# Inverse roots of the norms in a hybrid DeltaNet block: a GpSimd power in place of ScalarE's logarithm and exponential

## Chip, cores and metric

The kernel runs on the 8 cores of one Trainium2 chip. All cores run the same program on their own 128 of 1024 latent tokens (and repeat the scans over the others); there is no communication between them. The metric is the device time of the slowest core in microseconds (us).

## What is computed

One trunk layer over 256 context and 1024 latent tokens of width 1024. Cut to the norms that matter here:

```python
def rmsnorm(u, gain):
    u32 = u.astype(jnp.float32)
    y = u32 * lax.rsqrt(jnp.mean(u32 * u32, axis=-1, keepdims=True) + EPS)
    return (y * gain.astype(jnp.float32)).astype(u.dtype)

# sub-layer 1: two token mixers on one input
    o = delta_rule_chunked(q, k, v, g, beta)          # 8 heads of 128, two directions
    o = rmsnorm(o, onorm) * jax.nn.silu(z)            # head norms
    ...
    mix = (g_dn * (y_dn @ w_branch_dn) + g_lru * (y_lru @ w_branch_lru)) @ w_out
    h = h + m_x[2] * rmsnorm(mix, g_post_mix)         # first norm of the last stage
# sub-layer 2: GeGLU with a 3x3 depthwise convolution
    u = modulate(rmsnorm(h, g_pre_ffn), ...)          # second norm of the last stage
    f = gelu(ffn_dwconv(f_gate) + b) * f_val
    h = h + m_x[5] * rmsnorm(f @ w_down, g_post_ffn)  # row norm at the end
```

## The kernel before

Five phases follow each other, each a block in which every engine has its own instruction list and waits on semaphores; between phases stands a barrier. They are the norm and modulation of the input, the projections, the RG-LRU, the deltanet, and the merge with the FFN. The change touches the last two.

**Deltanet.** Four pairs of heads, four rounds a pair (ROUNDS = 16): context, two rounds over the other tokens, and the round with the core's own tokens (`own`). A round is a window of 12 substeps. In each substep every engine issues, in this order, its part of up to four matrix inversions that are in flight for the next two rounds, and then its part of the serial steps over the state, at substeps 0, 4 and 8 and the few behind each. So the order of work is written out by hand, and is the same list of substeps on all engines. An inversion goes through 18 steps: GpSimd subtracts the identity (`unit`) and forms the low part of A (`low_a`, step 6), ScalarE forms the decays by Exp and copies (`tt`, `ut`) out of PSUM, VectorE masks (`xs`), TensorE multiplies; the low part is read by TensorE at step 16. In the serial steps ScalarE makes the new values (`new_values`, L1943) out of TensorE's products.

The outputs `o` of a pair (4 tiles of 128x128: two heads, two chunks) are normalised in the first round of the next pair, rounds 4, 8 and 12, by `finish` on VectorE: squares at substep 2, their sums `oss` (128x4) at 3, the product of `o` and the inverse roots `ors` at 7 (L1858), and the last product with gain and gate at 9 (L1861). TensorE transposes `o` at substep 8 (`head_rows`, L1668). The inverse roots are ScalarE's, `head_norm` at substep 5: exp(-0.5 ln(oss / 128 + eps)), two activations (L1955, L1957). Ln and Exp get a table load each. After the last round the same steps follow for the last pair.

**Merge and FFN.** The first norm needs sums over the channels, which lie over partitions: ScalarE squares, TensorE multiplies by ones into `ps_s`, ScalarE forms the inverse roots of 128x256 (`inverse_rms`, L2368 and L2370), VectorE scales (L2247) and adds the residual. VectorE meanwhile builds eight diagonals (L2241) for the gains. The second norm is the same on the new residual stream, with L2258 as its consumer. Then the FFN runs over 32 tiles, and at the end ScalarE squares the two halves of the result rows with an accumulator (L2424), adds the two sums (L2427) and forms Ln and Exp of one column (L2429, L2431); VectorE scales the rows, adds the residual and the output is stored.

Of the kernel before, what the change touches and what calls it, by code (L numbers as in the profile page):

```python
# [25 lines left out]
ALU = mybir.AluOpType  # L26
ACT = mybir.ActivationFunctionType
AX_X = mybir.AxisListType.X

P = 128  # L30
D = 1024
KT = D // P
# [5 lines left out]
OWN = OUT + 2 * GRID_W  # L38
T = N_CTX + SEQ
HEADS = 8  # L40
PAIRS = HEADS // 2
# [7 lines left out]
EPS = 1e-6  # L49
# [115 lines left out]
def norm_and_modulate(nc, sh, io):  # L165

    with ExitStack() as ctx:
        sb = lambda n, s, d=F32: ctx.enter_context(nc.sbuf_tensor(n, s, d))
# [6 lines left out]
        rs = sb("a_rs", [P, UN])  # L175
# [96 lines left out]
        def _(e):  # L272
            e.memset(sh.eps[:, 0:1], EPS).then_inc(eps_ok, 1)
            e.memset(sh.eps[:, 1:2], P * EPS).then_inc(eps_ok, 1)
            for k in range(1, KT):

                e.wait_ge(sq_ok, k + 1)
                wait(e, acc_ok, k - 1)
                e.tensor_tensor(acc[:], acc[:], sq[:, k % 2], ALU.add).then_inc(acc_ok, 1)
# [1042 lines left out]
def deltanet(nc, sh, io):  # L1322
# [4 lines left out]
    with ExitStack() as ctx:  # L1327
# [123 lines left out]
        def _(e):  # L1451
# [56 lines left out]
            def window(rnd):  # L1508
                for i in range(SUBSTEPS):
                    j = step_part(i, 0)  # L1510
                    if rnd >= 0 and j is not None and j < len(steps(rnd)) and not is_last(rnd, j):
                        key_decay(rnd, j)
                    for inverted, half, k in inversions(rnd, i):
                        invert(inverted, half, k)
                    if own(rnd) and i == STEP_AT[1] + 1 and 0 <= rnd < ROUNDS - 1:

                        e.wait_ge(qs_ps, 2 * pair(rnd) + 2)
                        e.wait_ge(end_ok, (SLOTS + 1) * (pair(rnd) + 1))
                        e.memset(st[:], 0.0).then_inc(st_ok, 1)

            for half in (1, 0):
                differences(0, half)
            for rnd in range(-2, ROUNDS):
                window(rnd)

        @block.tensor
# [161 lines left out]
        def _(e):  # L1688
# [159 lines left out]
            def finish(p, i):  # L1848
# [4 lines left out]
                if i == 3:  # L1853
                    e.wait_ge(osq_ok, 2 * p + 1)
                    e.tensor_reduce(oss[:], osq[:], AX_X, ALU.add).then_inc(osq_ok, 1)
                if i == 7:
                    e.wait_ge(oex, p + 1)
                    e.tensor_tensor(of_o, of_o, ors[:].unsqueeze(2).broadcast_to([P, 4, P]), ALU.mult).then_inc(orow, 1)  # L1858
# [31 lines left out]
        def _(e):  # L1890
# [61 lines left out]

            def head_norm(p):
                e.wait_ge(osq_ok, 2 * p + 2)
                e.activation(ors[:], oss[:], ACT.Ln, bias=sh.eps[:, 0:1], scale=1.0 / P).then_inc(oln, 1)  # L1955
                e.wait_ge(oln, p + 1)
                e.activation(ors[:], ors[:], ACT.Exp, scale=-0.5).then_inc(oex, 1)  # L1957

            def window(rnd):
                for i in range(SUBSTEPS):  # L1960
                    for inverted, half, k in inversions(rnd, i):
                        invert(inverted, half, k)
                    if rnd >= 0:
# [3 lines left out]
                        if j is not None and j < len(steps(rnd)) and swap_place(rnd, j):  # L1967
                            swapped_in(rnd, j)
                    if rnd > 0 and rnd % ROUNDS_PER_PAIR == 0 and i == 5:
                        head_norm(pair(rnd) - 1)  # L1970

# [8 lines left out]
            for rnd in range(-2, ROUNDS):  # L1980
                window(rnd)
            head_norm(PAIRS - 1)


def merge_and_ffn(nc, sh, io, out):


    with ExitStack() as ctx:
# [122 lines left out]
        @block.gpsimd  # L2111
        def _(e):
            e.memset(wide[:], 0.0).then_inc(zero, 1)
            e.memset(img[:], 0.0).then_inc(zero, 1)

        @block.tensor
# [87 lines left out]
        def _(e):  # L2204
# [32 lines left out]


            for k in range(KT):
                wait(e, gain_ps, k - 1)  # L2240
                e.tensor_scalar(diag[:, k % 2], sh.ident, sh.post_ffn[:, k:k + 1], None, ALU.mult).then_inc(diag_ok, 1)  # L2241

            e.wait_ge(rs_ok, 1)
            e.wait_ge(x_in, 16)
# [7 lines left out]


            e.wait_ge(rs_ok, 2)
            scalar = lambda i: sh.core[:, C_WIN + i:C_WIN + i + 1]
# [52 lines left out]
            for n in range(MERGE, len(JOBS)):  # L2308
# [5 lines left out]
                if kind == "val":  # L2314
# [5 lines left out]
                    if t == FF_TILES - 1:  # L2320
                        product(t)

            e.wait_ge(frs_ok, 1)
            e.wait_ge(gain_ok, 2)
# [11 lines left out]
        def _(e):  # L2336
# [28 lines left out]

            def inverse_rms(norm):
                e.wait_ge(ss_mm, KT * norm + KT)
                e.activation(rs[:, norm], ps_s[:, OWN * norm:OWN * norm + OWN], ACT.Ln, bias=sh.eps[:, 0:1], scale=1.0 / D).then_inc(ln_ok, 1)  # L2368
                e.wait_ge(ln_ok, norm + 1)
                e.activation(rs[:, norm], rs[:, norm], ACT.Exp, scale=-0.5).then_inc(rs_ok, 1)  # L2370

            inverse_rms(0)
            for half in range(2):
                e.wait_ge(gain_ps, 4 * half + 4)
                e.activation(gain[:, 512 * half:512 * half + 512], ps_g[half][:], ACT.Copy).then_inc(gain_ok, 1)
            for k in range(KT):
                e.wait_ge(h_ok, k + 1)
                wait(e, ss_mm, KT + k - 1)
                e.activation(sq[:, k % 2], hs[:, k], ACT.Square).then_inc(sq_ok, 1)
            inverse_rms(1)  # L2380
            e.wait_ge(zero, 2)
# [44 lines left out]

            e.activation(fss[:, 2:3], fss[:, 0:1], ACT.Identity, bias=fss[:, 1:2]).then_inc(fln_ok, 1)  # L2427
            e.wait_ge(fln_ok, 1)
            e.activation(fss[:, 3:4], fss[:, 2:3], ACT.Ln, bias=sh.eps[:, 0:1], scale=1.0 / D).then_inc(fln_ok, 1)  # L2429
            e.wait_ge(fln_ok, 2)  # L2430
            e.activation(fss[:, 3:4], fss[:, 3:4], ACT.Exp, scale=-0.5).then_inc(frs_ok, 1)  # L2431


def build(nc, io, out):
    sh = Shared()
    with ExitStack() as ctx:
# [19 lines left out]
        sh.ident, sh.ones = sh.consts[:, 0], sh.consts[:, 1]  # L2456
        sh.eps = sb("eps", [P, 2])
        per_token = lambda n: sb(n, [P, NCH, 16])
# [131 lines left out]
```

## Time and profile before

| | |
|---|---|
| time, median of 3 runs (lowest to highest) | 1626.32 us (1624.51 to 1630.09) |
| time of the profiled execution | 1625.84 us |
| its span, slowest core (all cores 1610.4 to 1624.0) | 1624.0 us |
| mean granted TensorE clock of the cores | 0.929 to 0.937 |
| TensorE busy, of the span | 1404.2 us, 86% |
| VectorE busy | 1068.7 us, 66% |
| ScalarE busy | 887.5 us, 55% |
| GpSimd busy | 190.3 us, 12% |
| the deltanet, from the first decays to the last product | about 779 to 1290 us |
| merge and FFN | about 1291 us to the end |

The span runs from the first to the last instruction of a core; some 2 us of launch lie around it. Busy shares are means over phases with quite different limits, so the stretches around each norm are read by themselves. A granted clock of 1.00 is 2.4 GHz, 0.50 is 1.2 GHz.

### The profile page before, as it was taken

The numbers are of one execution on the slowest core, as the hardware profiler recorded it, in microseconds if no ns is written. First come the engines' busy times: TensorE is split into PE (matmuls) and PEld (weight loads), VectorE is DVE, ScalarE is ACT, GpSimd is POOL, SyncE is SP. The second block draws the span as 40 slices with busy tenths as digits, with TensorE's granted clock in tenths as the row PEclk, the third lists the DMA queues.
The fourth block names the chain that finished last, engine by engine and source line by source line (L and its number), as shares of the span: only waits on it lengthen the run. The fifth ranks groups of instructions, "written<-read, shape, count | busy, mean of one in ns | idle before, by whom it ended". The sixth has DMA issues, their size and how long they took to land. (4 is left out here: it accounts for less than half of the span.)

```text
span 1624.0 us, 25312 instructions; the slowest of 8 cores (1610.4 to 1624.0 us)
## 1 busy us (share of the span) xinstructions
PE 1404.2 (86%) x9740; PEld 1288.9 (79%) x9740; DVE 1068.7 (66%) x1939; ACT 887.5 (55%) x1498; POOL 190.3 (12%) x256
## 2 busy tenths in 40 slices
PE   2569999999879999971499999999999689699997
PEld 1269999999878888860499989989989588588885
DVE  2627777777744988885367766767756555776664
ACT  4415565555536889984266666666666335622222
POOL 0000000000000000000334333334233100000000
PEclk9879999999979999995599998999989799799999
DMA  8333444444242222201531004014010184077672
GB/s 257 117 109 107 159 159 159 159 160 148 83 155 78 72 83 91 81 17 24 177 101 55 13 14 137 12 29 121 17 48 1 49 301 156 31 236 259 241 250 112
DMA packets 70760, 185.96 MB, mean 115 GB/s; under 512 B 12576, under 2 KB 35760, under 8 KB 67440
## 3 DMA queue, kind: packets, MB, share of 16 engines
q1 hardware_dynamic: 59744, 158.00, 30.3%
q10 hardware_dynamic: 10896, 26.33, 4.5%
q8 instruction: 79, 1.29, 0.3%
q14 instruction: 41, 0.34, 0.1%
HBM read 162.72 MB, written 21.58 MB: 113 GB/s over the span
## 5 line engine op out<-in xcount | busy, mean ns | idle before, releaser
L456 PE MATMUL p_ps_d<-u_hi,p_w_hi 128*128 128x396 f32 (+3 forms) x672 | 209.4, 312 | 32.5 <-DVE p_w_lo L323 32.5
L456 PE MATMUL p_ps_d<-u_hi,p_w_lo 128*128 128x396 f32 (+3 forms) x672 | 207.6, 309 | 0.0
L456 PE MATMUL p_ps_d<-u_lo,p_w_hi 128*128 128x396 f32 (+3 forms) x672 | 206.8, 308 | 0.0
L1731 DVE TENSOR_TENSOR d_xs<-d_ps_x,d_level 128x512 fp32r<-128x512 f32 (+1 forms) x192 | 118.3, 650 | 78.9 <-PE d_ps_x L1573 78.6
L1904 ACT ACTIVATE d_tt<-d_ps_x 128x512 fp32r<-128x512 f32 (+1 forms) x192 | 110.3, 574 | 88.0 <-PE d_ps_x L1585 87.4
L456 PEld LDWEIGHTS p_ps_d<-u_hi,p_w_hi 128*128 128x128 f32 x672 | 127.3, 189 | 32.9 <-DVE p_w_lo L323 32.5
L999 PE MATMUL l_ps_d<-u_hi,l_w_hi 128*128 128x256 f32 (+3 forms) x448 | 141.3, 315 | 11.9 <-DVE l_w_lo L323 11.9
L999 PE MATMUL l_ps_d<-u_hi,l_w_lo 128*128 128x256 f32 (+3 forms) x448 | 135.4, 302 | 0.0
L999 PE MATMUL l_ps_d<-u_lo,l_w_hi 128*128 128x256 f32 (+3 forms) x448 | 134.9, 301 | 0.0
L1585 PE MATMUL d_ps_x<-d_xs,d_ut 128*128 128x256 f32 x720 | 124.0, 293 | 9.7 <-DVE d_xs L1731 9.7
L456 PEld LDWEIGHTS p_ps_d<-u_hi,p_w_lo 128*128 128x128 f32 x672 | 127.6, 190 | 0.2
L456 PEld LDWEIGHTS p_ps_d<-u_lo,p_w_hi 128*128 128x128 f32 x672 | 127.3, 189 | 0.0
L1588 PE MATMUL d_ps_u<-d_ut,d_xs 128*128 128x128 f32 x720 | 117.5, 285 | 0.0
L1573 PE MATMUL d_ps_x<-d_tt,d_ah 128*128 128x256 f32 x720 | 111.0, 295 | 6.1 <-ACT d_tt L1904 4.9
L1585 PEld LDWEIGHTS d_ps_x<-d_xs,d_ut 128*128 128x128 f32 x720 | 103.6, 201 | 13.2 <-DVE d_xs L1731 12.5
L2171 PE MATMUL m_ps_g<-m_yd,m_w_hi 128*128 128x256 f32 x512 | 104.2, 294 | 10.2 <-DVE m_yd L2207 10.2
L1916 ACT ACTIVATE d_ut<-d_ps_u 128x512 fp32r<-128x512 f32 (+1 forms) x192 | 111.0, 578 | 2.5 <-PE d_ps_u L1588 2.5
L1573 PEld LDWEIGHTS d_ps_x<-d_tt,d_ah 128*128 128x128 f32 x720 | 99.4, 202 | 8.1 <-ACT d_tt L1904 6.6
L1588 PEld LDWEIGHTS d_ps_u<-d_ut,d_xs 128*128 128x128 f32 x720 | 101.2, 201 | 0.0
L323 DVE TENSOR_TENSOR p_w_lo<-p_raw,p_w_hi 128x1024 fp32r<-128x1024 f32 x33 | 40.4, 1224 | 86.1 <-ACT p_w_hi L316 86.1
L999 PEld LDWEIGHTS l_ps_d<-u_hi,l_w_hi 128*128 128x128 f32 x448 | 85.3, 190 | 13.5 <-DVE l_w_lo L323 12.0
L2171 PEld LDWEIGHTS m_ps_g<-m_yd,m_w_hi 128*128 128x128 f32 x512 | 84.2, 195 | 12.4 <-issue 7.6
(314 smaller groups left out, 3430.3 us busy)
## 6 DMA issues: line engine op xcount, KB each, us to landing
m_raw<-in_w_up SPq DMA_DIRECT2D x43, 512.0 KB, 5.8
p_raw<-in_w_in SPq DMA_DIRECT2D x32, 512.0 KB, 4.5
p_ada_w<-in_w_ada SPq DMA_DIRECT2D x16, 1024.0 KB, 5.9
l_raw<-in_w_in SPq DMA_DIRECT2D x32, 512.0 KB, 3.9
merge_raw<-in_w_up SPq DMA_DIRECT2D x21, 512.0 KB, 5.9
m_raw<-in_w_down SPq DMA_DIRECT2D x20, 512.0 KB, 3.7
a_ada_w<-in_w_ada SPq DMA_DIRECT2D x8, 1024.0 KB, 15.9
d_rbt<-decay_scratch SPq DMA_DIRECT2D x60, 128.0 KB, 4.2
```

The costliest lines, as they stand in the source:

```text
L323: e.tensor_tensor(w.lo[:, slot], w.raw[:, raw], w.hi[:, slot].bitcast(F32), ALU.subtract).then_inc(w.lo_ok[slot], 1)
L456: mm = e.matmul(ps_d[no % 3][:, 0:width], wt[:, slot, k, :], u[:, k, c0:c0 + width], start=(i == 0), stop=(i == 3 * KT - 1))
L999: mm = e.matmul(ps_d[no % 4][:, 0:width], wt[:, slot, k, :], u[:, k, c0:c0 + width], start=(i == 0), stop=(i == 3 * KT - 1))
L1573: mm = e.matmul(of4(ps_x[place_of(rnd, half)])[:, x:wide(x, n)], ah[place_of(rnd, half)][:, x], tt[place_of(rnd, half)][:, x:wide(x, n)], ...
L1585: mm = e.matmul(of4(ps_x[place_of(rnd, half)])[:, x:wide(x, n)], ut[place_of(rnd, half)][:, x], xs[place_of(rnd, half)][:, x:wide(x, n)], ...
L1588: mm = e.matmul(q(ps_u[place_of(rnd, half)], x), xs[place_of(rnd, half)][:, x], ut[place_of(rnd, half)][:, x], start=True, stop=True)
L1731: e.tensor_tensor(by_two(xs[place_of(rnd, half)], n), by_two(of4(ps_x[place_of(rnd, half)]), n), spread(level_mask[:, s:s + n // 2, l, :]) ...
L1904: e.activation(tt[place_of(rnd, half)][:, 0:n], of4(ps_x[place_of(rnd, half)])[:, 0:n], ACT.Copy).then_inc(tt_ok[half], 1)
L1916: e.activation(ut[place_of(rnd, half)][:, 0:n], of4(ps_u[place_of(rnd, half)])[:, 0:n], ACT.Copy).then_inc(ut_ok[half], 1)
L2171: mm = e.matmul(ps_g[t % 2][:, 0:OWN], wt[:, slot, k], part_of_v[:, k], start=(k == 0 and m == 0), stop=(k == KT - 1 and m == 2))
```

## The change

A third column of the small constant tile `eps` holds -0.5. Each inverse root is formed in two steps by other engines: VectorE writes the mean plus epsilon (multiply and add in one instruction), and GpSimd raises it to the power -0.5 in place (a two-operand instruction whose second operand is the constant, broadcast). In the deltanet VectorE's step stands at substep 4 and GpSimd's at substep 5. In the last stage the first mean stands behind the diagonals on VectorE. At the end the addition of the two halves moves to VectorE too. Names: PE is TensorE, DVE VectorE, ACT ScalarE, POOL GpSimd.

```diff
@@ norm_and_modulate, vector
             e.memset(sh.eps[:, 1:2], P * EPS).then_inc(eps_ok, 1)
+            e.memset(sh.eps[:, 2:3], -0.5).then_inc(eps_ok, 1)
@@ deltanet, gpsimd
                         e.memset(st[:], 0.0).then_inc(st_ok, 1)
+                    if rnd > 0 and rnd % ROUNDS_PER_PAIR == 0 and i == 5:
+                        head_norm(pair(rnd) - 1)
+
+            def head_norm(p):
+                e.wait_ge(oln, p + 1)
+                e.tensor_tensor(ors[:], ors[:], sh.eps[:, 2:3].broadcast_to([P, 4]), ALU.pow).then_inc(oex, 1)
...
             for rnd in range(-2, ROUNDS):
                 window(rnd)
+            head_norm(PAIRS - 1)
@@ deltanet, vector, finish
                     e.tensor_reduce(oss[:], osq[:], AX_X, ALU.add).then_inc(osq_ok, 1)
+                if i == 4:
+                    e.wait_ge(osq_ok, 2 * p + 2)
+                    e.tensor_scalar(ors[:], oss[:], 1.0 / P, EPS, ALU.mult, ALU.add).then_inc(oln, 1)
@@ deltanet, scalar
-            def head_norm(p):
-                e.wait_ge(osq_ok, 2 * p + 2)
-                e.activation(ors[:], oss[:], ACT.Ln, bias=sh.eps[:, 0:1], scale=1.0 / P).then_inc(oln, 1)
-                e.wait_ge(oln, p + 1)
-                e.activation(ors[:], ors[:], ACT.Exp, scale=-0.5).then_inc(oex, 1)
...
-                    if rnd > 0 and rnd % ROUNDS_PER_PAIR == 0 and i == 5:
-                        head_norm(pair(rnd) - 1)
...
-            head_norm(PAIRS - 1)
@@ merge_and_ffn, gpsimd
             e.memset(img[:], 0.0).then_inc(zero, 1)
+            for norm in range(2):
+                e.wait_ge(ln_ok, norm + 1)
+                e.tensor_tensor(rs[:, norm], rs[:, norm], sh.eps[:, 2:3].broadcast_to([P, OWN]), ALU.pow).then_inc(rs_ok, 1)
+            e.wait_ge(fln_ok, 2)
+            e.tensor_tensor(fss[:, 3:4], fss[:, 3:4], sh.eps[:, 2:3], ALU.pow).then_inc(frs_ok, 1)
@@ merge_and_ffn, vector
+            def mean_square(norm):
+                e.wait_ge(ss_mm, KT * norm + KT)
+                e.tensor_scalar(rs[:, norm], ps_s[:, OWN * norm:OWN * norm + OWN], 1.0 / D, EPS, ALU.mult, ALU.add).then_inc(ln_ok, 1)
+
             for k in range(KT):
                 wait(e, gain_ps, k - 1)
                 e.tensor_scalar(diag[:, k % 2], sh.ident, sh.post_ffn[:, k:k + 1], None, ALU.mult).then_inc(diag_ok, 1)
 
+            mean_square(0)
             e.wait_ge(rs_ok, 1)
...
+            mean_square(1)
             e.wait_ge(rs_ok, 2)
...
+            e.wait_ge(fss_ok, 2)
+            e.tensor_tensor(fss[:, 2:3], fss[:, 0:1], fss[:, 1:2], ALU.add).then_inc(fln_ok, 1)
+            e.wait_ge(fln_ok, 1)
+            e.tensor_scalar(fss[:, 3:4], fss[:, 2:3], 1.0 / D, EPS, ALU.mult, ALU.add).then_inc(fln_ok, 1)
             e.wait_ge(frs_ok, 1)
@@ merge_and_ffn, scalar
-            def inverse_rms(norm):
-                e.wait_ge(ss_mm, KT * norm + KT)
-                e.activation(rs[:, norm], ps_s[:, OWN * norm:OWN * norm + OWN], ACT.Ln, bias=sh.eps[:, 0:1], scale=1.0 / D).then_inc(ln_ok, 1)
-                e.wait_ge(ln_ok, norm + 1)
-                e.activation(rs[:, norm], rs[:, norm], ACT.Exp, scale=-0.5).then_inc(rs_ok, 1)
-
-            inverse_rms(0)
...
-            inverse_rms(1)
...
-            e.activation(fss[:, 2:3], fss[:, 0:1], ACT.Identity, bias=fss[:, 1:2]).then_inc(fln_ok, 1)
-            e.wait_ge(fln_ok, 1)
-            e.activation(fss[:, 3:4], fss[:, 2:3], ACT.Ln, bias=sh.eps[:, 0:1], scale=1.0 / D).then_inc(fln_ok, 1)
-            e.wait_ge(fln_ok, 2)
-            e.activation(fss[:, 3:4], fss[:, 3:4], ACT.Exp, scale=-0.5).then_inc(frs_ok, 1)
@@ build
-        sh.eps = sb("eps", [P, 2])
+        sh.eps = sb("eps", [P, 3])
```

## Rows read from the trace of the kernel before

**Rows 1.** The profile page, its first line: the span and its core.

```profile
span 1624.0 us, 25312 instructions; the slowest of 8 cores (1610.4 to 1624.0 us)
```

**Rows 2.** Timeline, ScalarE, round 4: start, duration, engine, line, operation [idle before <-releaser].

```profile
962.25 1.14 ACT L1943 ACTIVATE d_vn<-d_ps_s,beta 128x128 f32<-128x128 f32 x4 [0.18 <-PE d_ps_s L1646]
963.41 1.28 ACT L1955 ACT_TABLE_LOAD   x1
...
965.02 1.28 ACT L1957 ACT_TABLE_LOAD   x1
...
966.43 0.61 ACT L1894 ACTIVATE d_dec<-d_dec 128x512 f32<-128x512 f32 x1
```

**Rows 3.** Timeline, VectorE, round 4.

```profile
962.67 1.02 DVE L1731 TENSOR_TENSOR d_xs<-d_ps_x,d_level 128x512 fp32r<-128x512 f32 x2 [1.40 <-PE d_ps_x L1573]
967.08 1.12 DVE L1709 SCALAR_TENSOR_TENSOR d_at<-d_ps_x,neg_beta,d_dec 128x128 f32<-128x128 f32 x4 [3.38 <-ACT d_dec L1894]
...
969.15 0.95 DVE L1858 TENSOR_TENSOR d_o<-d_o,d_ors 128x512 f32<-128x512 f32 x1
```

**Rows 4.** Timeline, TensorE, round 4.

```profile
967.58 1.21 PE L1573 MATMUL d_ps_x<-d_tt,d_ah 128*128 128x256 f32 x6 [1.56 <-ACT d_tt L1904]
970.15 1.12 PE L1668 MATMUL d_ps_o<-consts,d_o 128*128 128x128 f32 x4 [1.37 <-DVE d_o L1858]
```

**Rows 5.** Timeline, ScalarE: the new values around round 0's end, and of round 5.

```profile
851.37 1.14 ACT L1943 ACTIVATE d_vn<-d_ps_s,beta 128x128 f32<-128x128 f32 x4 [0.18 <-PE d_ps_s L1646]
...
867.30 1.15 ACT L1943 ACTIVATE d_vn<-d_ps_s,beta 128x128 f32<-128x128 f32 x4 [0.73 <-PE d_ps_s L1646]
...
986.78 1.15 ACT L1943 ACTIVATE d_vn<-d_ps_s,beta 128x128 f32<-128x128 f32 x4 [0.63 <-PE d_ps_s L1646]
```

**Rows 6.** Windows: us, busy us (instructions) of five engines, TensorE clock, DMA share, GB/s.

```profile
855.00:860.00 5.00, 4.66 (x38) 4.26 (x36) 2.46 (x6) 3.55 (x9) 4.84 (x8) 1.00 0.46 105
...
965.00:970.00 5.00, 2.15 (x16) 1.71 (x14) 2.92 (x9) 3.95 (x9) 1.72 (x2) 0.95 0.00 0
970.00:975.00 5.00, 4.85 (x23) 4.85 (x24) 2.36 (x5) 2.44 (x6) 4.27 (x7) 0.50 0.07 12
...
980.00:985.00 5.00, 5.00 (x34) 5.00 (x32) 2.80 (x9) 2.35 (x5) 0.48 (x1) 0.68 0.96 363
```

**Rows 7.** Timeline, VectorE, round 0.

```profile
855.65 1.02 DVE L1731 TENSOR_TENSOR d_xs<-d_ps_x,d_level 128x512 fp32r<-128x512 f32 x2 [0.43 <-PE d_ps_x L1573]
...
859.38 0.69 DVE L1737 TENSOR_TENSOR d_xs<-d_ps_x,d_twice 128x512 fp32r<-128x512 f32 x1 [2.11 <-PE d_ps_x L1598]
```

**Rows 8.** Timeline, GpSimd, round 4.

```profile
949.88 0.74 POOL L1462 TENSOR_TENSOR d_at<-d_at,consts 128x256 f32<-128x256 f32 x1 [6.70 <-DVE d_at L1709]
...
954.15 0.73 POOL L1488 TENSOR_TENSOR d_al<-d_at,d_ah 128x256 fp32r<-128x256 f32 x1 [0.95 <-ACT d_ah L1923]
968.28 1.27 POOL L1462 TENSOR_TENSOR d_at<-d_at,consts 128x512 f32<-128x512 f32 x1 [13.40 <-DVE d_at L1709]
```

**Rows 9.** Groups of VectorE by line and form: busy us, mean ns | idle before.

```profile
L625 DVE TENSOR_TENSOR m_ada<-p_ps_x,par 128x4 f32<-128x4 f32 x8 | 1.3, 163 | 0.9 <-PE p_ps_x L492 0.2
```

**Rows 10.** Timeline, VectorE, the head norm behind the last round.

```profile
1284.32 0.69 DVE L1855 TENSOR_REDUCE d_oss<-d_osq 128x4 f32<-128x512 f32 x1
1286.88 0.69 DVE L1858 TENSOR_TENSOR d_o<-d_o,d_ors 128x512 f32<-128x512 f32 x1 [1.88 <-ACT d_ors L1957]
```

**Rows 11.** Timeline, VectorE and TensorE, the two norms of the last stage.

```profile
1383.93 0.88 DVE L2247 SCALAR_TENSOR_TENSOR m_hs<-m_hs,v_post_mix,m_rs 128x256 f32<-128x256 f32 x2 [0.37 <-ACT m_rs L2370]
...
1394.71 1.27 DVE L2258 SCALAR_TENSOR_TENSOR m_yl<-m_hs,v_pre_ffn,m_rs 128x256 f32<-128x256 f32 x3 [4.85 <-ACT m_rs L2370]
...
1385.64 6.27 PE L2135 MATMUL m_ps_s<-m_sq,consts 128*128 128x256 f32 x16 [1.54 <-ACT m_sq L2379]
```

**Rows 12.** Timeline, ScalarE and VectorE, the row norm at the end.

```profile
1614.63 0.20 ACT L2424 ACTIVATION_READ_ACCUMULATOR m_x<-m_ps_d 128x1 f32 x1
...
1618.32 1.41 DVE L2328 SCALAR_TENSOR_TENSOR m_x<-m_ps_d,m_fss,m_gain 128x512 f32<-128x512 f32 x2 [8.08 <-ACT m_fss L2431]
```

## Prediction, made before the changed kernel was run

> **What bounds the kernel now.** The page comes first: one execution with a span of 1624.0 us on the slowest core [rows 1]. No single engine is full over the whole of it, so each of the places that the change touches has to be read by itself. There are seven in time: three head norms inside the deltanet rounds, one behind the last round, two norms of the last stage and one row norm at the very end. For each I asked the timeline of ScalarE what the norm costs there, and then the timelines of the other engines who stands still meanwhile.
>
> *The three head norms in the rounds.* ScalarE ends its new values at 963.39 (962.25 + 1.14) and comes to the decays of the next round only at 966.43; two table loads of 1.28 us each and two short activations lie between, 3.04 us in all [rows 2]. While they run VectorE stands 3.38 us for the decays [rows 3], and TensorE 1.56 us for a copy of ScalarE and then 1.37 us for the scaled heads [rows 4]. That is not the whole price. Round 0 is the twin of rounds 4, 8 and 12: the same products, steps and inversions, but no pair behind it whose heads are to be normalised. From its second new values to the first of the next round it takes 867.30 - 851.37 = 15.93 us; round 4 takes 986.78 - 962.25 = 24.53 us for the same work [rows 2, 5]. The windows say where the other 5.56 us go: the granted TensorE clock is 1.00 (2.4 GHz) in the twin and still 0.95 from 965 to 970, 0.50 (1.2 GHz) from 970 on and 0.68 from 980 to 985 [rows 6]. In the stretch in which it fell TensorE was busy 2.15 of 5 us; the twin has 4.66. So a stall of 3 us is paid nearly three times over, 8.60 us a round. Rounds 8 and 12 and the other cores repeat the pattern.
>
> *The other four.* Behind the last round, in the last stage's norms and in the last row norm the whole core waits for the two activations and their loads, and VectorE's idle time in front of the consumer is the price to look at [rows 10 to 12].
>
> **The change, part by part.** The sum is made against the profiled execution, 1624.0 us of span and 1625.8 us of time; the median of the runs, 1626.3 us, is 0.5 us above it.
>
> *A, three head norms in the rounds.* Removed: 3.04 us of ScalarE each. If nothing is added the round becomes its twin, a gain of 8.60 us. What it has over the twin and keeps: the product of heads and inverse roots on VectorE (0.95 us, 0.69 us where GpSimd is quiet [rows 3, 10]), four transposes on TensorE, the last product on VectorE. In the twin VectorE is through with the state at 855.22 and idles 0.43 us before the masks of the next level at 855.65, and 2.11 us later on [rows 7]. The head product (0.69 to 0.95) fills the 0.43 and pushes the masks by 0.3 to 0.5 us; the transposes lie in front of the level's products on TensorE and end about when the masks do; the last product falls into the 2.11. I take 0.6 us, so a gain of 8.0 us a round and 24.0 us for three. If everything kept went on the path, 0.95 for the head product and the transposes' 1.12 us [rows 3, 4], it would be 6.5 us a round; if all were hidden 8.6: 19.5 to 25.8 us.
>
> Added here: one small VectorE operation (mean and epsilon, 128x4), 0.16 us by the row of that size [rows 9], right in front of 1.40 us in which VectorE idles [rows 3]: nothing. And a power of 128x4 on GpSimd, which waits for it. GpSimd runs far ahead: what is queued behind the power is the low part of A, which ran at 954.15 and now can't before some 961, and behind that the unit step that today starts at 968.28 and would in a round like the twin some 3 us earlier [rows 8]. Nobody needs the low part before the sixteenth step of that inversion, a round later; so the wait costs nothing as long as the power is done in the 3 us or so between about 961 and the unit step. No DMA is moved, and no queue but GpSimd's gets a new wait in the rounds.
>
> *B, the head norm behind the last round.* The sums end at 1284.32 + 0.69 = 1285.01 and the product starts at 1286.88 [rows 10], 1.87 us. After: 0.16 us on VectorE, a small GpSimd operation, three handovers of 0.04 to 0.1 us. A plain GpSimd operation takes 0.74 us at 128x256 and 1.27 at 128x512 [rows 8], so about 0.20 us plus 2.1 ns a column; a power of four columns is little more than the 0.20, say 0.3. 0.16 + 0.3 + 0.2 = 0.66: gain 1.2 us.
>
> *C, the two norms of the last stage.* The price of the power of 128x256, X, is the one unknown that matters, and it is paid twice on the path. First norm: VectorE builds the diagonals ahead of the new operation and is through with them at 1383.93 - 0.37 = 1383.56; the old roots come 0.37 us later [rows 11], for the two loads lie beside the diagonals. After: the mean on VectorE (about 0.4 us, three products of that size take 1.27), handovers of 0.1, and X, all behind the diagonals. So a loss of 0.1 + X. Second norm: the last sum ends at 1385.64 + 6.27 = 1391.91, VectorE goes on at 1394.71 [rows 11], 2.80 us later; after, 0.4 + 0.15 + X: a gain of 2.25 - X. Together 2.15 - 2X.
>
> What is X? No row shows a power. From below it is a plain two-operand operation, 0.74 us; less is excluded, since the power has those two operands too. From above: a power is a logarithm, a product and an exponential made of plain steps, and each plain pass of 256 columns costs 1.27 - 0.74 = 0.53 us [rows 8]; thirty such passes, none overlapped, are 16 us. I take 4 us, some seven passes, nearer to the row that exists than to the pile of thirty, which is no row. Then C is a loss of 5.9 us; at 0.74 a gain of 0.7, at 16 a loss of 30.
>
> *D, the row norm at the end.* ScalarE's sums are there at 1614.63 + 0.20 = 1614.83 and VectorE starts at 1618.32 [rows 12], 3.49 us with two loads. After: two small VectorE operations of 0.16, a GpSimd one of 0.2 to 0.3, handovers 0.2: 0.8. Gain 2.7 us. Nothing covers this stretch, it counts in full.
>
> *Sum.* 24.0 + 1.2 + 2.15 - 2X + 2.7 = 30.0 - 2X; at X = 4, 22.0 us. 1625.8 - 22.0 = 1603.8, and by the median 1604.3; forecast 1604.
>
> Where the Trainium skill bears on this: here a load takes 1.28 us and the next activation follows at once [rows 2]. The page "ScalarE: Activation LUTs", section "What ACT_TABLE_LOAD costs", adds a drain of about 1.38 us to each load, 2.66 us a switch. By that the stretch would be 5.8 us instead of the 3.04 that the trace has, and the trace decides. Against the change speaks "GPSIMD Engine Reference", section "Performance pitfalls for Q7 kernels": a chain of dependent fp32 steps costs 4 cycles each on GpSimd. An estimate by that page and its 1.2 GHz: a chain of 20 steps that nothing overlaps is 67 ns a column, X = 17 us, and the sum 4 us of loss. That is the third rival below, priced there by rows.
>
> **The rivals.**
> 1. *The clock falls all the same.* The removed stall leaves the wait for the head product, and if TensorE's clock drops on that, a round gains only 3.04 - 0.6 = 2.4 us, 7.3 in three; 13.3 - 2X, at X = 4 5.3 us: 1620.5. For it: the 1.37 us wait is for that very product. Against: that product started late because of the decays; in the twin's time TensorE's products before the level end at about 856.1, when the heads are ready at 856.0, and stretches with 4.66 of 5 us busy kept the full clock [rows 6].
> 2. *The power is nearly a plain operation*, X = 0.7 to 1.5. Then 30.0 - 2 = 28 us of gain: 1598. For: two-operand operations on GpSimd cost 2.1 ns a column. Against: in this trace logarithm and exponential exist only on ScalarE, each with its table load; a power does the work of both.
> 3. *Slower: the power in the last stage eats everything.* From X = 15 us (59 ns a column, 28 plain passes) the two norms cost what the rounds give, and from 17.5 us it is over 0.3% slower; at X = 22 it is 1640. In the rounds even then four columns take under 0.6 us, so A stands. For: both powers stand alone on the path with nothing beside them, and no row bounds a function of this kind on GpSimd. Against: it needs about 28 times the plain price per column.
> 4. *The removed loads come back elsewhere.* Exp stays ScalarE's table from the first decay to the first Gelu once Ln is gone, so no load has a reason to appear. It is counted in the first case.
>
> **How the numbers follow.** The clock stays and X is between 1.5 and 6 us: 0.45 (1598 to 1611, forecast 1604). X under 1.5 (rival 2): 0.20, 1596 to 1599. The clock stays and X is 6 to 12: 0.13, 1608 to 1620. Rival 1: 0.08, 1615 to 1626 and more. Rival 3, X from 12 on: 0.14, 1620 and more. Rival 2 with A at 25.8 gives the low end; two in ten are left out, all above: 1596 to 1620. About 0.3%, 5 us, can be told from no change. Faster by more: 0.45 + 0.20 + 0.13 and 0.03 of rival 1, 0.81. Within: X from 12.5 to 17.5 (0.06) and 0.03 of rival 1, 0.09. Slower by more: 0.08 of rival 3 and 0.02 of rival 1, 0.10.
>
> **What would show it.** In the profile after, no table load between the first decay and the first Gelu, and none at the end. From the second new values of round 4 to the next round's first about 16.5 us instead of 24.5, with a granted clock of 1.00 throughout; if it is 0.50 again, rival 1. The GpSimd rows of 128x256 at 4 us; each microsecond more adds two to the time, and VectorE's wait before the first scaled product grows by just X. The forecast is wrong if X is over 6, if the low part of A is waited for by TensorE, or if the rows of the end show more than 1 us between the sums and the last product.

## The result and the profile after

| | before | after |
|---|---|---|
| time, median (lowest to highest) | 1625.63 us (1624.51 to 1630.09) | 1681.43 us (1676.26 to 1682.98) |
| time of the profiled execution | 1625.84 us | 1676.26 us |
| span of the slowest core; middle of the two dies | 1624.0 us; 1616.4 and 1616.5 us | 1674.5 us; 1667.2 and 1668.7 us |
| GpSimd busy | 190.3 us | 278.7 us |

The changed kernel takes 1.033 times the time of the one before (95% interval 1.030 to 1.036): slower by some 55 us, where 22 us of gain were forecast. In some executions of these kernels the cores of one die are granted a lower clock (0.80 to 0.90) and the time is 3 to 8% longer; the ratios here leave them out, and such were 8 of 17 executions of the two kernels below that keep only narrow powers and 2 of 18 of the kernel before beside them. The page of the changed kernel, its span, its busy times, two rows of the slices, the shares of the chain that ended last and the GpSimd group of the last stage (line, engine, operation, count, busy time, mean ns of one, idle time before and its releaser):

```profile
span 1674.5 us, 25300 instructions; the slowest of 8 cores (1662.8 to 1674.5 us)
...
PE 1385.8 (83%) x9740; PEld 1270.1 (76%) x9740; DVE 1067.7 (64%) x1948; ACT 863.2 (52%) x1469; POOL 278.7 (17%) x263
...
PE   3479999999599999931999999999986931299998
...
POOL 0000000000000000001544353443400057500000
...
issue 13%; POOL 5%; PE 3%; DVE 1%; DMA 1%; ACT 1%; SPq 1%; DVEq 0%; POOLq 0%; ACTq 0%
...
L2119 POOL TENSOR_TENSOR m_rs<-m_rs,eps 128x256 f32<-128x256 f32 x2 | 82.2, 41121 | 101.0 <-DVE m_rs L2248 101.0
```

Against the span of [rows 1] the engine to look at is the least busy one. GpSimd gained 88 us, 82.2 of them in two instructions of 41.12 us. In the three slices where its row says 5, 7, 5, TensorE's row says 3, 1, 2. And these two instructions are 5% of the chain that ended last. The windows over the two (stretch, length, busy time and count of PE, PEld, DVE, ACT, POOL, granted clock, DMA share, GB/s) show next to nothing beside them:

```profile
1357.00:1398.00 41.00, 0.24 (x3) 0.04 (x1) 0.03 (x1) 0.60 (x1) 40.89 (x1) 0.54 0.00 0
1407.00:1448.00 41.00, 0.00 (x0) 0.00 (x0) 0.00 (x0) 0.00 (x0) 41.00 (x1) 0.55 0.00 0
```

So GpSimd's share of 17% of the span says little; what counts is where that time lies.

*The last stage.* VectorE around the two wide norms (start, duration, engine, line, operation [idle before <-releaser]):

```profile
1356.18 0.51 DVE L2252 TENSOR_SCALAR m_diag<-consts,v_post_ffn 128x128 f32<-128x128 f32 x2 [0.36 <-PE m_ps_g L2152]
1356.61 0.42 DVE L2248 TENSOR_SCALAR m_rs<-m_ps_s 128x256 f32<-128x256 f32 x1
...
1398.27 0.88 DVE L2259 SCALAR_TENSOR_TENSOR m_hs<-m_hs,v_post_mix,m_rs 128x256 f32<-128x256 f32 x2 [41.24 <-POOL m_rs L2119]
...
1406.41 0.42 DVE L2248 TENSOR_SCALAR m_rs<-m_ps_s 128x256 f32<-128x256 f32 x1 [2.21 <-PE m_ps_s L2142]
1448.07 1.28 DVE L2271 SCALAR_TENSOR_TENSOR m_yl<-m_hs,v_pre_ffn,m_rs 128x256 f32<-128x256 f32 x3 [41.23 <-POOL m_rs L2119]
```

and TensorE's sums for the second of them, in the timeline of TensorE:

```profile
1399.98 6.39 PE L2142 MATMUL m_ps_s<-m_sq,consts 128*128 128x256 f32 x16 [42.75 <-ACT m_sq L2389]
```

Each norm is one wait for one releaser. The first scaled product comes 1398.27 - 1356.69 = 41.58 us behind the last diagonal, where it came 0.37 us behind it [rows 11]: 41.2 us lost. The second norm's last sum ends at 1406.37 and VectorE goes on at 1448.07, 41.70 us for 2.80: 38.9 us lost. The mean on VectorE costs 0.42 us, as taken.

*Round 4.* ScalarE from the second new values of the round to the next round's first:

```profile
958.47 1.14 ACT L1954 ACTIVATE d_vn<-d_ps_s,beta 128x128 f32<-128x128 f32 x4 [0.18 <-PE d_ps_s L1654]
959.49 0.65 ACT L1905 ACTIVATE d_dec<-d_dec 128x512 f32<-128x512 f32 x1
...
974.78 1.14 ACT L1954 ACTIVATE d_vn<-d_ps_s,beta 128x128 f32<-128x128 f32 x4 [0.72 <-PE d_ps_s L1654]
```

The decays follow the new values at once, and the distance is 974.78 - 958.47 = 16.31 us in place of 24.53 [rows 2]; on the eight cores and in rounds 8 and 12 it is 16.28 to 16.32. The windows over these 20 us (columns as above):

```profile
955.00:960.00 5.00, 5.00 (x47) 5.00 (x46) 3.57 (x10) 3.66 (x10) 2.10 (x2) 1.00 0.00 0
960.00:965.00 5.00, 4.90 (x40) 4.42 (x39) 4.83 (x13) 2.70 (x7) 3.63 (x4) 1.00 0.01 3
965.00:970.00 5.00, 4.82 (x41) 4.53 (x40) 2.76 (x6) 3.42 (x10) 2.39 (x5) 1.00 0.43 137
970.00:975.00 5.00, 4.76 (x40) 4.66 (x41) 3.15 (x11) 2.90 (x7) 2.41 (x3) 1.00 0.93 290
```

The granted clock is 1.00 throughout, where [rows 6] have 0.50 from 970 on and still 0.68 from 980 to 985, and no window has TensorE below 4.76 of 5 us. It is 1.00 over the same stretch in rounds 4, 8 and 12 of all eight cores. VectorE and GpSimd at the norm in the same round, a timeline of each:

```profile
956.81 0.16 DVE L1866 TENSOR_SCALAR d_ors<-d_oss 128x4 f32<-128x4 f32 x1
...
962.24 0.97 DVE L1869 TENSOR_TENSOR d_o<-d_o,d_ors 128x512 f32<-128x512 f32 x1
963.13 1.01 DVE L1739 TENSOR_TENSOR d_xs<-d_ps_x,d_level 128x512 fp32r<-128x512 f32 x2
```

```profile
957.05 1.40 POOL L1526 TENSOR_TENSOR d_ors<-d_ors,eps 128x4 f32<-128x4 f32 x1 [7.64 <-DVE d_ors L1866]
958.42 0.73 POOL L1489 TENSOR_TENSOR d_al<-d_at,d_ah 128x256 fp32r<-128x256 f32 x1
961.37 1.29 POOL L1463 TENSOR_TENSOR d_at<-d_at,consts 128x512 f32<-128x512 f32 x1 [2.22 <-DVE d_at L1717]
```

The power is through at 958.45 and its product starts at 962.24, so 1.40 us of it are hidden with 3.8 us to spare. The low part of A (L1489) stood behind it and came at once; nobody waited. The unit step still finds GpSimd idle.

*The last head norm and the end.* All engines in both places:

```profile
1255.82 0.69 DVE L1863 TENSOR_REDUCE d_oss<-d_osq 128x4 f32<-128x512 f32 x1
1256.54 0.17 DVE L1866 TENSOR_SCALAR d_ors<-d_oss 128x4 f32<-128x4 f32 x1
1256.79 1.01 POOL L1526 TENSOR_TENSOR d_ors<-d_ors,eps 128x4 f32<-128x4 f32 x1 [22.23 <-DVE d_ors L1866]
1257.83 0.69 DVE L1869 TENSOR_TENSOR d_o<-d_o,d_ors 128x512 f32<-128x512 f32 x1 [1.12 <-POOL d_ors L1526]
...
1667.57 0.20 ACT L2433 ACTIVATION_READ_ACCUMULATOR m_x<-m_ps_d 128x1 f32 x1
1667.81 0.16 DVE L2337 TENSOR_TENSOR m_fss<-m_fss 128x1 f32<-128x1 f32 x1 [4.62 <-ACT m_x L2433]
1668.00 0.15 DVE L2339 TENSOR_SCALAR m_fss<-m_fss 128x1 f32<-128x1 f32 x1
1668.23 0.55 POOL L2121 TENSOR_TENSOR m_fss<-m_fss,eps 128x1 f32<-128x1 f32 x1 [220.20 <-DVE m_fss L2339]
1668.82 1.41 DVE L2345 SCALAR_TENSOR_TENSOR m_x<-m_ps_d,m_fss,m_gain 128x512 f32<-128x512 f32 x2 [0.66 <-POOL m_fss L2121]
```

From the sums to the product 1257.83 - 1256.51 = 1.32 us, where it took 1.87 [rows 10]: 0.55 won. At the end 1668.82 - 1667.77 = 1.05 us for 3.49 [rows 12]: 2.44 won.

### The profile page after: what moved, and what is told of

The parts are those of the page before. It is cut to its first block and busy times, and to the rows that moved or that the text cites. A ratio compares the mean times of both kernels' runs of the same rounds, so it can differ in the third digit from the quotient of the medians.

```text
span 1674.5 us, 25300 instructions; the slowest of 8 cores (1662.8 to 1674.5 us)
## 1 busy us (share of the span) xinstructions
PE 1385.8 (83%) x9740; PEld 1270.1 (76%) x9740; DVE 1067.7 (64%) x1948; ACT 863.2 (52%) x1469; POOL 278.7 (17%) x263
## 5 line engine op out<-in xcount | busy, mean ns | idle before, releaser
L1593 PE MATMUL d_ps_x<-d_xs,d_ut 128*128 128x256 f32 x720 | 119.8, 286 | 9.7 <-DVE d_xs L1739 9.7
L1596 PE MATMUL d_ps_u<-d_ut,d_xs 128*128 128x128 f32 x720 | 113.2, 278 | 0.0
L1593 PEld LDWEIGHTS d_ps_x<-d_xs,d_ut 128*128 128x128 f32 x720 | 99.2, 193 | 13.8 <-DVE d_xs L1739 13.2
L1581 PE MATMUL d_ps_x<-d_tt,d_ah 128*128 128x256 f32 x720 | 107.1, 287 | 1.7 <-ACT d_tt L1910 0.8
L2119 POOL TENSOR_TENSOR m_rs<-m_rs,eps 128x256 f32<-128x256 f32 x2 | 82.2, 41121 | 101.0 <-DVE m_rs L2248 101.0
L1581 PEld LDWEIGHTS d_ps_x<-d_tt,d_ah 128*128 128x128 f32 x720 | 95.2, 193 | 3.7 <-ACT d_tt L1915 2.3
L1596 PEld LDWEIGHTS d_ps_u<-d_ut,d_xs 128*128 128x128 f32 x720 | 96.9, 194 | 0.0
```

Of the source, the lines that this page charges most:

```text
L1581: mm = e.matmul(of4(ps_x[place_of(rnd, half)])[:, x:wide(x, n)], ah[place_of(rnd, half)][:, x], tt[place_of(rnd, half)][:, x:wide(x, n)], ...
L1593: mm = e.matmul(of4(ps_x[place_of(rnd, half)])[:, x:wide(x, n)], ut[place_of(rnd, half)][:, x], xs[place_of(rnd, half)][:, x:wide(x, n)], ...
L1596: mm = e.matmul(q(ps_u[place_of(rnd, half)], x), xs[place_of(rnd, half)][:, x], ut[place_of(rnd, half)][:, x], start=True, stop=True)
L2119: e.tensor_tensor(rs[:, norm], rs[:, norm], sh.eps[:, 2:3].broadcast_to([P, OWN]), ALU.pow).then_inc(rs_ok, 1)
```

## The experiments

What had to be shown was now: the narrow powers (four columns, one column) give back what the prediction says, and two instructions of 41 us on the path take 80 us. The rival: the change costs in other ways too, through GpSimd's queue or the clock, so that undoing the wide norms would leave a loss. Behind it stood the question what the price of a power depends on: columns, elements or values. In the cuts of the edits, three points stand for lines left out.

**The narrow powers alone.** The two wide norms go back to ScalarE's logarithm and exponential; all else of the changed kernel stays.

```diff
@@ merge_and_ffn, gpsimd
-            for norm in range(2):
-                e.wait_ge(ln_ok, norm + 1)
-                e.tensor_tensor(rs[:, norm], rs[:, norm], sh.eps[:, 2:3].broadcast_to([P, OWN]), ALU.pow).then_inc(rs_ok, 1)
@@ merge_and_ffn, vector
...
-            mean_square(0)
...
-            mean_square(1)
@@ merge_and_ffn, scalar
...
+            inverse_rms(0)
...
+            inverse_rms(1)
```

> The changed kernel with the two 128x256 norms of the last stage back on ScalarE (Ln and Exp, as before); head norms (128x4) and row norm (128x1) stay a VectorE mean and a GpSimd power. Theory: the power costs some 0.16 us a column (41.12 us at 256 columns, 1.0 to 1.4 at 4, 0.55 at 1), so only the wide ones lose; the rounds give 3 x 8.2 = 24.7 us, the last head norm 0.5, the row norm 2.4: 1625.6 - 27.6 = 1598 us. Rival, that the gain in the rounds is an accident of this run's cores and the rest of the change carries a cost of its own elsewhere (GpSimd's longer queue): 1605 to 1626.

Measured: 0.983 of the kernel before (95% 0.977 to 0.990), lowest time 1595.36 us. In its profiled execution (1614.72 us) cores 4 and 5 reach the first decays of the deltanet at 793 and 794 us and the other six at 771 to 777, so that loss lies ahead of all that was changed. As the interval is wide, the same kernel ran once more, beside more executions of the kernel before:

> narrow_only once more, with more rounds, since its first six times lay between 1595 and 1727 us. Theory: 1625.6 - 27.6 = 1598 us where no core is disturbed, a ratio near 0.983. Rival, that the version itself has a slower way to run: half of its times over 1610 again, while those of before keep within some us.

Measured: 0.9875 (0.9835 to 0.9916), profiled execution 1600.91 us; the ratio of 0.983 that was expected lies just below the interval. The rival's sign was there too: four of the six times are over 1610 us (1612.54, and three over 1700, as were two of eleven of the kernel before), and whether the change has a part in that stays open. The slowest core is a poor ruler for terms of a few us, since it lies some 10 us above the middle one and is another core each time; the middles of the two dies fell from 1616.4 and 1616.5 us to 1587.6 and 1589.5 us, 28 us, where the three narrow parts, read in the trace of the changed kernel, add up to 24.7 + 0.55 + 2.44 = 27.7. So the narrow powers do about what they were predicted to do, and by these ratios this kernel is faster than the one before and the changed one, by the slowest core 14 to 27 us faster than the one before.

**The wide powers alone.** The other half of the same cut, the edit again against the changed kernel: head norms and row norm are ScalarE's, as in the kernel before, and the two powers of 128x256 stay.

```diff
@@ deltanet, gpsimd
-                    if rnd > 0 and rnd % ROUNDS_PER_PAIR == 0 and i == 5:
-                        head_norm(pair(rnd) - 1)
...
@@ deltanet, scalar
+                    if rnd > 0 and rnd % ROUNDS_PER_PAIR == 0 and i == 5:
+                        head_norm(pair(rnd) - 1)
...
@@ merge_and_ffn, gpsimd
-            e.wait_ge(fln_ok, 2)
-            e.tensor_tensor(fss[:, 3:4], fss[:, 3:4], sh.eps[:, 2:3], ALU.pow).then_inc(frs_ok, 1)
...
```

> The kernel before with only the two 128x256 norms of the last stage by the GpSimd power. Theory: 41.2 us more at the first norm, 38.9 at the second, 0.7 for square sums at the lower clock: 1625.6 + 80.8 = 1706 us, and the rounds at 24.5 us as before. Rival, that a part of the loss comes from elsewhere in the change: under 1690.

Measured: 1706.28 us in one execution, 80.4 us above the profiled execution of the kernel before (the two norms lost 41.2 + 38.9 = 80.1 in the changed kernel). The rounds are back at 23.7 to 25.3 us. In the view of the tile m_rs (count: shortest, median and longest in ns, first and last start):

```profile
L2118 POOL TENSOR_TENSOR m_rs<-m_rs,eps x2: 41120/41120/41121, 1384.9 to 1434.7; 128x256 f32<-128x256 f32 x2
```

The two parts add up: 80.4 - 28 is 52, and the middles of the changed kernel lie 51.5 us above those of before.

**Half of the columns.** Each wide power goes over 128 of its 256 columns; for the others VectorE writes the constant 0.1, so this kernel leaves out half of each norm and its output is not that of the block.

```diff
@@ merge_and_ffn, gpsimd
-                e.tensor_tensor(rs[:, norm], rs[:, norm], sh.eps[:, 2:3].broadcast_to([P, OWN]), ALU.pow).then_inc(rs_ok, 1)
+                e.tensor_tensor(rs[:, norm, 0:P], rs[:, norm, 0:P], sh.eps[:, 2:3].broadcast_to([P, P]), ALU.pow).then_inc(rs_ok, 1)
...
```

> The changed kernel with the two wide powers over 128 of the 256 columns only; the other 128 columns of the inverse roots are the constant 0.1. Theory, the price goes by columns and is wholly on the path: each power 20.7 instead of 41.1 us, so 40.8 us less than the changed kernel: 1640 us. Rival, a part of the 41 us is hidden or fixed: over 1650.

Measured: 1640.12 us in one execution. In the view of groups by line:

```profile
L2119 POOL TENSOR_TENSOR m_rs<-m_rs,eps 128x128 f32<-128x128 f32 x2 | 41.4, 20722 | 98.5 <-DVE m_rs L2249 98.5
```

Half the columns, half the price: 2 x 20.4 = 40.8 us are taken off the two instructions. The time fell by 1676.3 - 1640.1 = 36 us by the profiled executions, by 41 against the median of the changed kernel. The stretches settle it, in the mean of the eight cores: from the last head product to the first scaled product of the last stage 20.3 us less, from there to the second norm's again 20.3, together 40.6; the 4 us that the profiled execution lacks lie in the deltanet, which this edit does not touch (484.8 us from the first decays to the last head product, against 481.1). The powers are wholly on the path.

**What the price of a power depends on.** The kernel with narrow powers, and in the stretch in which its GpSimd idles beside the merge, ahead of the two wide norms, five powers and one product on a scratch tile: 128, 64 and 16 columns of 128 partitions, 128 columns of 32 partitions, 128 columns of ones, and a plain product. `data` are decay factors, `half` the constant -0.5, broadcast.

```diff
@@ merge_and_ffn, gpsimd
...
+            for at, n in ((0, 128), (128, 64), (192, 16)):
+                e.tensor_tensor(pw[:, at:at + n], data[:, 0:n], half(P, n), ALU.pow)
+            e.tensor_tensor(pw[0:32, 208:336], data[0:32, 0:128], half(32, 128), ALU.pow)
+            e.tensor_tensor(pw[:, 336:464], sh.ones, half(P, 128), ALU.pow)
+            e.tensor_tensor(pw[:, 464:592], data[:, 0:128], half(P, 128), ALU.mult)
```

> narrow_only with six extra GpSimd operations behind the memsets of the last stage, whose results nobody reads: powers of 128x128, 128x64 and 128x16 of positive decay factors, the first 32 partitions x 128, 128x128 of ones, and a plain product of 128x128. Theory, the price goes by columns: 0.39 + 0.159 n us, so 20.7, 10.6 and 2.9 us, 20.7 again at 32 partitions and for ones, the product about 0.4. Rival, a price by elements: 5.5 us at 32 partitions. Rival, a price by values: ones cheap. The kernel's time stays within 3 us of narrow_only, since GpSimd is idle there.

The view of the tile m_pw on core 2 (ns, shortest, median, longest):

```profile
L2121 POOL TENSOR_TENSOR m_pw<-eg,eps x3: 2892/10512/21044, 1267.3 to 1298.8; 128x128 f32<-128x128 f32 x1, 128x64 f32<-128x64 f32 x1, 128x16 f32<-128x16 f32 x1
L2122 POOL TENSOR_TENSOR m_pw<-eg,eps x1: 20717/20717/20717, 1301.6 to 1301.6; 32x128 f32<-32x128 f32 x1
L2123 POOL TENSOR_TENSOR m_pw<-consts,eps x1: 20707/20707/20707, 1322.3 to 1322.3; 128x128 f32<-128x128 f32 x1
L2124 POOL TENSOR_TENSOR m_pw<-eg,eps x1: 390/390/390, 1343.0 to 1343.0; 128x128 f32<-128x128 f32 x1
```

From 16 to 64 columns (10.51 - 2.89) / 48 = 0.159 us a column, and 0.35 us remain as a start. That line gives 20.7 for 128 columns, 41.1 for 256, 0.99 for four and 0.51 for one, where 20.7 to 21.0, 41.1, 1.01 and 0.55 were measured. A quarter of the partitions costs the same (20.72), and so do ones (20.71; the decay factors 21.04): neither the price by elements nor the one by values. The plain product of the same shape takes 0.39 us: the power is 53 times dearer. As GpSimd has nothing else to do there, these 76 us of powers cost the kernel nothing that shows: one execution took 1600.13 us.

**The heads alone.** The row norm goes back to ScalarE too, so that only the head norms keep a power.

```diff
@@ merge_and_ffn, gpsimd
-            e.wait_ge(fln_ok, 2)
-            e.tensor_tensor(fss[:, 3:4], fss[:, 3:4], sh.eps[:, 2:3], ALU.pow).then_inc(frs_ok, 1)
@@ merge_and_ffn, vector
...
@@ merge_and_ffn, scalar
+            e.activation(fss[:, 2:3], fss[:, 0:1], ACT.Identity, bias=fss[:, 1:2]).then_inc(fln_ok, 1)
...
+            e.activation(fss[:, 3:4], fss[:, 2:3], ACT.Ln, bias=sh.eps[:, 0:1], scale=1.0 / D).then_inc(fln_ok, 1)
...
+            e.activation(fss[:, 3:4], fss[:, 3:4], ACT.Exp, scale=-0.5).then_inc(frs_ok, 1)
```

> narrow_only with the row norm at the end back on ScalarE too, so only the head norms are changed. Theory: the row norm is worth 2.45 us (3.49 us between the last sum and the scaled rows before, 1.04 after), so 1600.5 us, and the rounds alone hold 24.7 of the gain. Rival, that the output's transfer or another core hides the row norm: the same time as narrow_only.

Measured: 0.9844 (0.9819 to 0.9869), profiled execution 1604.59 us, lowest 1599.47. The intervals of this kernel and of the one with the row norm's power overlap, so the 2.4 us can't be told by the time. They are read in the rows: here ScalarE's sums end at 1593.62 and VectorE multiplies at 1597.11, 3.49 us with two table loads of 1.28 us between, and in the kernel with narrow powers the same stretch is 1.04 us. Nothing hides it: from the second norm to that product the eight cores take 223.3 us in the mean here and 220.9 in the kernel with narrow powers.

**What the stall costs, and why.** The prediction charges 8.6 us to a stall of 3 us, by the clock. Three kernels, each the one with narrow powers plus a stall put into rounds 4, 8 and 12 at the old place on ScalarE. The first has the two activations of before, on four columns that nobody reads, with their table loads:

```diff
@@ deltanet, scalar, window
+                    if rnd > 0 and rnd % ROUNDS_PER_PAIR == 0 and i == 5:
+                        e.activation(junk5[:, 0:4], sh.consts[:, 1, 0:4], ACT.Ln, bias=sh.eps[:, 0:1], scale=1.0 / P)
+                        e.activation(junk5[:, 4:8], sh.consts[:, 1, 4:8], ACT.Exp, scale=-0.5)
```

> narrow_only, and ScalarE does a Ln and an Exp of 128x4 of a constant at substep 5 of rounds 4, 8 and 12, whose results nobody reads; so the two table loads are back and nothing waits for them but ScalarE's own queue. Theory, the stall of ScalarE's queue is all that a round lost, directly 3 us and the rest by the clock: the stretch of new values 24 to 24.6 us again, granted clock 0.50 for some 13 us, time 1598 + 24 = 1622. Rival, that the head product had been late because its roots came late: the stretch 19 to 20 us, 1609.

Measured: 1626.85 us in one execution, 26 us above the 1600.9 of the same kernel without. ScalarE on core 0:

```profile
954.87 1.14 ACT L1955 ACTIVATE d_vn<-d_ps_s,beta 128x128 f32<-128x128 f32 x4 [0.19 <-PE d_ps_s L1655]
956.03 1.28 ACT L1976 ACT_TABLE_LOAD   x1
...
957.62 1.28 ACT L1977 ACT_TABLE_LOAD   x1
```

The next round's new values start at 979.38, 24.51 us after those of 954.87. It is 24.4 to 24.9 us in 22 of 24 rounds and 20.8 in two (one of 24 in the kernel before), though the heads no longer depend on these activations. So the whole price of a round is the stall in ScalarE's queue, 8.2 us for 3.0.

From the first load to the decays it is again 959.03 - 956.03 = 3.00 us. By the Trainium skill, "ScalarE: Activation LUTs", section "What ACT_TABLE_LOAD costs", two switches of 2.66 us would make it over 5.3; this run disagrees, as the trace before did.

The other two take plain copies in place of the loads, five of 128x512 and (with 2 for each 5) two:

```diff
@@ deltanet, scalar, window
+                    if rnd > 0 and rnd % ROUNDS_PER_PAIR == 0 and i == 5:
+                        for c in range(5):
+                            wait(e, junk_ok, 5 * (pair(rnd) - 1) + c)
+                            e.activation(junk5[:], sh.consts[:, 2:6].rearrange("p c n -> p (c n)"), ACT.Copy).then_inc(junk_ok, 1)
```

> narrow_only with five such copies, 3.2 us, no table load. Theory, that a stall of ScalarE's queue of about 3 us makes TensorE run dry and its clock fall, whatever ScalarE does in it: the stretch 24 to 25 us, granted clock 0.50, 1622. Rival, that the table loads themselves do it: 16.3 + 2 to 3 us, clock 1.00, 1605.

> narrow_only, and ScalarE does two plain copies of 128x512 (about 0.6 us each, no table load) at substep 5 of rounds 4, 8 and 12, whose results nobody reads. Theory, the length of the stall decides: 1.3 us are just about ScalarE's idle time there (1.24 us in the twin round), so the stretch is 16.3 to 17.5 us, the clock stays at 1.00 and the time is within 4 us of narrow_only. Rival, that any stall drops the clock: 21 us and more a round, 1612.

With five copies the time was 1635.35 us, with two 1630.79; but beside them the kernel before took 1636.73 us itself, so both are read by their rounds and not by their times. With five copies (timeline of ScalarE, then the windows of core 0, columns as above):

```profile
970.77 1.14 ACT L1956 ACTIVATE d_vn<-d_ps_s,beta 128x128 f32<-128x128 f32 x4 [0.18 <-PE d_ps_s L1656]
971.78 3.29 ACT L1979 ACTIVATE d_junk<-consts 128x512 f32<-128x512 f32 x5
```

```profile
975.00:980.00 5.00, 2.42 (x12) 2.13 (x13) 4.37 (x12) 2.75 (x7) 3.16 (x4) 0.78 0.00 0
980.00:985.00 5.00, 5.00 (x26) 5.00 (x25) 1.04 (x3) 2.43 (x5) 2.82 (x5) 0.50 0.44 113
```

From 970.77 to the next new values at 995.25 it is 24.48 us, and 24.3 to 25.2 in all rounds but one (20.85): no table load, the same price, the same fall of the clock to 0.50. With two copies the expectation missed. A round took 17.45 to 17.47 us in 16 of 24, its stall of 1.2 us and no more, but 21.5 to 22.9 in the other eight, and there the clock fell; five of these are on cores 0 to 2, three on cores 4 to 6. Round 4 of core 2, where it fell, windows and then the transposes of the heads on TensorE:

```profile
970.00:975.00 5.00, 3.73 (x21) 3.29 (x20) 4.04 (x9) 2.49 (x6) 5.00 (x8) 0.78 0.00 0
975.00:980.00 5.00, 5.00 (x25) 5.00 (x25) 2.17 (x4) 1.29 (x4) 0.95 (x1) 0.50 0.95 335
```

```profile
971.83 0.66 PE L1678 MATMUL d_ps_o<-consts,d_o 128*128 128x128 f32 x4 [1.20 <-DVE d_o L1871]
```

and the same of round 8 of the same core, where it stayed, as far behind its new values:

```profile
1087.73:1092.73 5.00, 3.72 (x31) 3.28 (x29) 4.04 (x9) 2.90 (x8) 5.00 (x8) 1.00 0.02 5
1092.73:1097.73 5.00, 4.83 (x40) 4.53 (x40) 3.38 (x7) 2.92 (x7) 0.97 (x1) 1.00 0.93 329
```

```profile
1089.57 0.66 PE L1678 MATMUL d_ps_o<-consts,d_o 128*128 128x128 f32 x4 [1.20 <-DVE d_o L1871]
```

The new values start at 965.88 and 1083.61, so the transposes come 5.95 and 5.96 us behind them, after the same wait of 1.20 us; up to here the rows of ScalarE and TensorE agree to 0.01 us or so, and then one round goes on at half the clock and the other does not. Some falls thus come at a stall less than half as long as the one removed. What decides between the two outcomes at 1.2 us is open; these rows do not tell it.

## Why the prediction was wrong

The forecast was 1604 us; it is 1681. The step that failed, and it carried the sign, is *What is X?*: "I take 4 us", with "thirty such passes, none overlapped, are 16 us" as the upper end. X is 41.12 us. The other steps, with what they measured, in us of gain:

| step | predicted | measured |
|---|---|---|
| A, three head norms in the rounds | 24.0 (19.5 to 25.8) | 3 x (24.53 - 16.31) = 24.7 |
| B, the head norm behind the last round | 1.2 | 0.55 |
| C, two norms of the last stage, 2.15 - 2X | -5.9 at X = 4 | -41.2 - 38.9 = -80.1 |
| D, the row norm | 2.7 | 2.44 |
| sum | 22.0 | -52.4 |

At X = 41.12 the prediction's own 30.0 - 2X is -52.2, hence 1625.8 + 52.2 = 1678.0 us, between the profiled execution (1676.3) and the median (1681.4). The structure of C was right to 0.1 us: behind the diagonals, twice on the path, two us for each one of X. Only the size was off, by ten times.

- *How the size went wrong.* The bracket's upper end was not a bound. It took the price of a plain column from rows and multiplied it with a count of passes that no row gives, and that count was a guess for a function that no row of the trace shows on this engine. Measured, a column costs 159 ns against 2.1 ns for a plain one in [rows 8], as much as 76 plain passes. Then the value was put near the low end, since the plain operation was "the row that exists", though that row is of another kind of work. With no row of a power the range should have been left open above, and the 0.14 for rival 3 is what such a bracket does to the chances: the price at which the sign turns, X = 15, lay inside it, and all of X from 12 on got one chance in seven.
- *Rival 3* is what happened, with a higher price than its example of 22. Its remark that both powers stand alone on the path is the one that decided. Its "four columns take under 0.6 us" was too low (1.01 us, in the rounds 1.40), but A stood all the same.
- *The estimate of 67 ns a column.* The run shows 159. The rule that the estimate rests on, of the Trainium skill, "GPSIMD Engine Reference", section "Performance pitfalls for Q7 kernels" (4 cycles for each dependent fp32 step), pointed the right way. By that page's figures 159 ns would be some 48 dependent steps, an estimate; no run here shows how many there are.
- *A, the clock.* Held, and shown from both sides: without the stall 16.31 us and a clock of 1.00; with a stall of the old length, by loads or by copies, 24.5 us and 0.50 (20.8 in three of 48 rounds). Rival 1 (the clock falls anyway) did not happen in any of the 24 rounds. The prediction's 0.6 us for what the round keeps over its twin was 16.31 - 15.93 = 0.38. The head product took 0.97 us, by the upper of its two rows.
- *B* was over-counted by 0.65 us: a power of four columns is not "little more than the 0.20" but 1.01 us. The same mistake as X, small here because the columns are few. In the rounds it is 1.40 us and hidden.
- *D* was 0.26 us too high for that reason (0.55 us for one column). The prediction's own sign, more than 1 us between the sums and the last product, was met by a hair with 1.05.
- *The queue of GpSimd.* Right: the low part of A waited behind the power, and nobody waited for it.
- *Rival 4, loads that come back.* They don't: between the first decay and the first Gelu there is no load in the trace after, nor at the end.

## What to carry to other kernels

An operation that no row shows on that engine is the term to leave wide open, and if it stands on the path of a kernel twice, it is the term that decides: ask first at which price the sign turns, and then what in the profile excludes that price. Moving a function off ScalarE to save its table loads pays where it is a few columns wide and has cover (here 24.7 us for three times four columns), and ruins the stage where it is 256 columns wide and alone on the path; cut such a change by width and take only the part that pays. A stall of 3 us in another engine's queue can cost nearly three times its length, when TensorE's clock falls on it (here 8.2 us for 3.0), so its worth is read from a stretch that does the same work without it.

## What the runs showed of the hardware

- GpSimd's power costs 0.35 us and 0.159 us for each column, with 32 partitions as with 128 (20.72 us) and with ones as with decay factors (20.71 and 21.04 us for 128 columns); a plain product of 128 columns is 0.39 us.
- Beside other work the same power of four columns took 1.40 us, and 1.01 us where VectorE stood idle.
- A stall of ScalarE of 1.2 us in a round left the clock at 1.00 in 16 of 24 rounds and brought it to 0.50 in eight; in the pair of rounds compared, of one core, the rows up to the fall are the same to 0.01 us or so.
